# Prompt attention with masked maxima and one bank wait a head; the first up group's weight sums without waits on products; token sums in two parts

### Which function is being tuned?

```python
proj = x @ w_in
att = attend(q, k, v)          # prompt: causal softmax attention, 16 heads of 64, 4 KV heads
rw, ... = rwkv7_mix(...)       # recurrence; for the 8 requests from a stored state
mix = concatenate([att, rw], axis=-1) @ w_out
x1 = layer_norm(DN_ALPHA * x + mix, ln1_g, ln1_b)
u = x1 @ w_up                  # 2048 x 11264
gp, up = u[..., :D_FF], u[..., D_FF:]
h = silu(causal_conv(gp)) * up
y = layer_norm(DN_ALPHA * x1 + h @ w_down, ln2_g, ln2_b)
```

### What does the change do?

Prompt attention: the maximum becomes one VectorE operation that reads the scores in PSUM, adds a mask from SBUF, writes the scaled scores to SBUF (`PR`) and keeps the minimum of the negated values; PE's mask matmul and VectorE's multiplication go; the exponential reads SBUF and works in place; scores wait for the maxima of the head before; VectorE's maxima of the next head come right after a head's normalising, ahead of the output copy and `recur(1)`; ScalarE's exponentials and copies alternate; the transposes have one wait a head. First up group: three sums get buffers of their own (`FIRST`), so that GpSimd waits for no product; VectorE's token sums wait for all of GpSimd's; the last 7 of 18 token sums move between the joins of the first group. Around the start of the down projection the loads of weights are issued ahead of some stores and reloads, and a product, a token sum and the weight sums change place.

```diff
+        FIRST = [BIG[:, o:o + 4 * P].rearrange("p (k n) -> p k n", n=P) for o in (14208, 14720, 15232)]
...
# PE, prompt attention
-                        pe.wait_ge(S["pexp_ev"], 4 * n + k + 1)
-                        nc.tensor.matmul(ps[:, i, 0:(i + 1) * P], Q2[j][rows, f, i * P:(i + 1) * P], KC[j][rows, 0:(i + 1) * P],
-                                         start=True, stop=False, skip_group_check=True)
-
-                        nc.tensor.matmul(ps[:, i, i * P:(i + 1) * P], ident, const("causal"),
-                                         start=False, stop=True, skip_group_check=True).then_inc(S["sc_mm"], 1)
+                    if n:
+                        pe.wait_ge(S["max_ev"], 4 * n + k - 3)
+                    nc.tensor.matmul(ps[:, i, 0:(i + 1) * P], Q2[j][rows, f, i * P:(i + 1) * P], KC[j][rows, 0:(i + 1) * P],
+                                     start=True, stop=True).then_inc(S["sc_mm"], 1)
...
-                        pe.wait_ge(S["pt_ev"], 4 * n + a + 2)
+                    if a == 3:
+                        pe.wait_ge(S["pt_ev"], 4 * n + 4)
...
# ScalarE, prompt attention
+                nc.scalar.activation(x, x, ACT.Exp, bias=STAT[:, 4 + n % 2, i:i + 1], scale=-1.0,
+                                     accum_out=STAT[:, 6 + n % 2, i:i + 1]).then_inc(S["pexp_ev"], 1)
+            for k in range(4):
+                block_exps(0, k)
+            for n in range(16):
+                for a in range(4):
+                    if n < 15:
+                        block_exps(n + 1, a)
+                    act.wait_ge(S["pt_mm"], 4 * n + a + 1)
...
# VectorE, prompt attention
-                        nc.vector.tensor_reduce(STAT[:, 2 + b, i:i + 1], ps[:, i, 0:(i + 1) * P], AX, ALU.max).then_inc(S["att_chain"], 1)
-                        dve.wait_ge(S["att_chain"], 5 * n + k + 1)
-                        nc.vector.tensor_scalar(STAT[:, 4 + b, i:i + 1], STAT[:, 2 + b, i:i + 1], -SCALE, None, ALU.mult).then_inc(S["max_ev"], 1)
...
+            def masked_max(n):
+
+                if n >= 2:
+                    dve.wait_ge(S["pt_mm"], 4 * n - 4)
+                for k, i in enumerate(BLOCKS):
+                    dve.wait_ge(S["sc_mm"], 4 * n + k + 1)
+                    off = i * (i + 1) // 2 * P
+                    nc.vector.tensor_tensor_reduce(out=PR[n % 2][:, off:off + (i + 1) * P], in0=ps[:, i, 0:(i + 1) * P],
+                                                   in1=MASK[:, (3 - i) * P:4 * P], scale=-SCALE, scalar=3e38, op0=ALU.add, op1=ALU.min,
+                                                   accum_out=STAT[:, 4 + n % 2, i:i + 1]).then_inc(S["max_ev"], 1)
...
+                l.then_inc(S["pnorm_ev"], 1)
+                if n < 15:
+                    masked_max(n + 1)
+                if n and b == 0:
+                    output(n // 2 - 1)
+                recur(1)
...
# VectorE, token sums and joins of the first up group
             def token_parts():
 
+                dve.wait_ge(S["sum_ready"], UP_SUM + UP_SUMS)
                 nc.vector.tensor_tensor(UX[0], XB[4], XB[6], ALU.subtract).then_inc(S["t_ready"], 1)
...
+                dve.wait_ge(S["prod"], UP_PROD + 3)
                 nc.vector.tensor_tensor(UX[5], UX[9], UX[3], ALU.subtract).then_inc(S["t_ready"], 1)
...
-                nc.vector.tensor_tensor(UX[12], UX[0], XB[7], ALU.subtract).then_inc(S["t_ready"], 1)
-                nc.vector.tensor_tensor(UX[13], XB[4], UX[7], ALU.add).then_inc(S["t_ready"], 1)
...
                 nc.vector.tensor_tensor(UV[7], UV[4], UV[8], ALU.add).then_inc(S["u2_ev"], 1)
+                if g == 0:
+                    nc.vector.tensor_tensor(UX[12], UX[0], XB[7], ALU.subtract).then_inc(S["t_ready"], 1)
...
# VectorE, ahead of the down projection
-                    token_sums(0, (2, 3))
+                    token_sums(0, (2,))
...
-                if g == UP_GROUPS - 1:
-                    dve.wait_ge(S["prod"], seen + 17)
-                    weight_sums(0)
...
+            dve.wait_ge(S["prod"], DOWN_PROD - UP_PRODUCTS + 17)
+            weight_sums(0)
+            token_sums(0, (3,))
...
# GpSimd, first weight sums
-                pool.wait_ge(S["prod"], UP_PROD + 3)
                 nc.gpsimd.tensor_tensor(UA[10], UA[14], UA[12], ALU.add).then_inc(S["sum_ready"], 1)
...
-                pool.wait_ge(S["prod"], UP_PROD + 4)
-                nc.gpsimd.tensor_tensor(UA[0], up_raw("up", 2, 1), UA[1], ALU.add).then_inc(S["sum_ready"], 1)
+                nc.gpsimd.tensor_tensor(FIRST[0], up_raw("up", 2, 1), UA[1], ALU.add).then_inc(S["sum_ready"], 1)
...
-                pool.wait_ge(S["prod"], UP_PROD + 5)
-                nc.gpsimd.tensor_tensor(UA[1], UA[3], UA[16], ALU.add).then_inc(S["sum_ready"], 1)
+                nc.gpsimd.tensor_tensor(FIRST[1], UA[3], UA[16], ALU.add).then_inc(S["sum_ready"], 1)
...
```

More of the change, by code:

```diff
@@ L274, in hybrid_layer_kernel @@
         STAT = WORK[:, 3328:3392].rearrange("p (j k) -> p j k", k=4)
+        MASK = at("MASK", [P, 512], 19464)[:, :]
         W2D = W[:, :, :].rearrange("p a n -> p (a n)")
@@ L584, in _ @@
                         sp.wait_ge(S["prod"], DOWN_PROD + 7 * ((t - 4) // 2) + 7)
+                    w_lo, w_hi = (x.rearrange("p (k n) -> p k n", n=P) for x in slot(n, m))
+                    cols = slice((2 * pair + m) * P, (2 * pair + m) * P + P)
+                    sp.dma_start(w_lo, wdown_v[0, :, k0:k0 + kc, cols]).then_inc(w_landed[1 + t % 3], 16)
+                    sp.dma_start(w_hi, wdown_v[1, :, k0:k0 + kc, cols]).then_inc(w_landed[1 + t % 3], 16)
                     if t == 3:
@@ L591, in _ @@
                         reload(28, 5)
[L592 to L595, removed]
                 if n == 9:
@@ new lines, in head_scores @@
+            def head_scores(n):
+                f, e = divmod(n % 4, 2)
+                j = n // 4 % 2
+                rows = slice(e * 64, e * 64 + 64)
+                if n % 4 == 0:
+                    pe.wait_ge(S["stat_copy"], n // 4 + 1)
+                for k, i in enumerate(BLOCKS):
[3 more added lines that the diff above has]
+                                     start=True, stop=True).then_inc(S["sc_mm"], 1)
@@ new lines, in _ @@
+            head_scores(0)
+            for n in range(16):
+                e, j, b = n % 2, n // 4 % 2, n % 2
+                rows = slice(e * 64, e * 64 + 64)
+                if n < 15:
+                    head_scores(n + 1)
+                pe.wait_ge(S["pnorm_ev"], n + 1)
+                for a in range(4):
+                    if a == 3:
+                        pe.wait_ge(S["pt_ev"], 4 * n + 4)
+                    for i in range(a, 4):
+                        off = i * (i + 1) // 2 * P
+                        last = nc.tensor.transpose(ps[:, 4 + a % 3, (i - a) * P:(i - a + 1) * P], PR[b][:, off + a * P:off + (a + 1) * P], ident)
+                    last.then_inc(S["pt_mm"], 1)
+                if e == 0:
+                    pe.wait_ge(S["ao_ev"], n // 2 + 1)
+                for a in range(4):
+                    pe.wait_ge(S["pt_ev"], 4 * n + a + 4)
+                    toff = sum(4 - x for x in range(a)) * P
+                    last = nc.tensor.matmul(ps[rows, 7, a * P:512], VS[j][:, a], PT[b][:, toff:toff + (4 - a) * P],
+                                            start=a == 0, stop=a == 3, skip_group_check=True)
+                last.then_inc(S["ao_mm"], 1)
@@ L1212, in up_group @@
                 pe.wait_ge(S["part_ev"], parts - 2)
-                up_product(7, UA[10], XB[5], True)
+                up_product(7, UA[10] if g else FIRST[2], XB[5], True)
                 pe.wait_ge(S["sum_ready"], summed + 2)
@@ L1327, in _ @@
                 product(n, A, a11, b11, True)
+                if n == 0:
+                    pe.wait_ge(S["part_ev"], DOWN_PART + 2 * n + 1)
+                    product(n, A, a12, b21, False)
                 pe.wait_ge(*landed(n, 1))
@@ L1332, in _ @@
                 product(n, B, a22, t4, True)
-                pe.wait_ge(S["part_ev"], DOWN_PART + 2 * n + 1)
-                product(n, A, a12, b21, False)
+                if n:
+                    pe.wait_ge(S["part_ev"], DOWN_PART + 2 * n + 1)
+                    product(n, A, a12, b21, False)
                 pe.wait_ge(S["sum_ready"], DOWN_SUM + 4 * n + 1)
@@ L1515, in _, with block_exps @@
             nc.scalar.activation(QSW.rearrange("p f n -> p (f n)"), ps[:, 7, 0:256], ACT.Copy).then_inc(S["qsw_ev"], 1)
-            act.sem_inc(S["pexp_ev"], 4)
             act.sem_inc(S["pt_ev"], 3)
[L1519 to L1535, removed]
+            def block_exps(n, k):
+                i = BLOCKS[k]
+                act.wait_ge(S["max_ev"], 4 * n + k + 1)
+                off = i * (i + 1) // 2 * P
+                x = PR[n % 2][:, off:off + (i + 1) * P]
+                nc.scalar.activation(x, x, ACT.Exp, bias=STAT[:, 4 + n % 2, i:i + 1], scale=-1.0,
+                                     accum_out=STAT[:, 6 + n % 2, i:i + 1]).then_inc(S["pexp_ev"], 1)
```

(77 more changed lines are left out.)

### What did one profiled run look like?

The page is one execution under the profiler, slowest core; times in us unless marked ns, Lnnn a source line. Parts: engine busy times, 40 slices in busy tenths (PEclk is TensorE's granted clock), DMA queues, the critical chain, the costliest instruction groups (busy, mean ns, idle before and its releaser), DMA issues.

```text
span 3284.6 us, 52588 instructions
## 1 busy us (share of the span) xinstructions
PE 3101.2 (94%) x21032; PEld 2488.3 (76%) x21032; DVE 1856.7 (57%) x3295; ACT 701.4 (21%) x1618; POOL 298.7 (9%) x522
## 2 busy tenths in 40 slices
PE   8999899999978989989599999999999999999997
PEld 6888678887754566678488888888888878888885
DVE  4334466657976533315867667666766743454457
ACT  1000144432213433311222222222222210000012
POOL 0000011100000344413200000000000000000000
PEclk9999899999979999999799999999999999999998
DMA  5322100013210478760132333233223242423232
GB/s 162 89 79 77 31 11 10 10 40 79 77 33 1 139 225 255 240 218 16 56 120 79 109 120 106 83 123 120 90 98 123 69 162 73 158 84 86 75 92 78
DMA packets 371078, 319.65 MB, mean 97 GB/s; under 512 B 23673, under 2 KB 355942, under 8 KB 368408
## 3 DMA queue, kind: packets, MB, share of 16 engines
q1 hardware_dynamic: 356020, 274.73, 27.3%
q0 software_dynamic: 14816, 41.57, 3.9%
HBM read 293.48 MB, written 22.74 MB: 96 GB/s over the span
## 4 chain that ended last, share of the span: by engine, by line
PE 85%; DVE 6%; issue 3%; ACT 2%; DMA 1%; SPq 1%; POOLq 1%; POOL 0%; DVEq 0%; ACTq 0%
PE ps L1193 31%; PE ps L1180 16%; PE ps L680 10%; PE ps L775 7%; PE ps L670 5%; PE ps L1022 4%; PE ps L1161 4%; PE ps L1010 1%; PE ps L985 1%; SPq L477 1%; POOLq L407 1%; PE ps L1118 1%; PE ps L988 1%; PE ps L1079 1%; DMA W<-in_cache_k_dram 1%
## 5 line engine op out<-in xcount | busy, mean ns | idle before, releaser
L1193 PE MATMUL ps<-BIG,UA 128*128 128x272 f32 x2288 | 539.0, 392 | 0.9 <-DVE BIG L2289 0.9
L1193 PEld LDWEIGHTS ps<-BIG,UA 128*128 128x128 f32 x2288 | 434.6, 190 | 91.2 <-issue 1.7
L1193 PE MATMUL ps<-XT,UA 128*128 128x272 f32 x1408 | 333.5, 392 | 0.3 <-issue 0.3
L1193 PEld LDWEIGHTS ps<-XT,UA 128*128 128x128 f32 x1408 | 267.4, 190 | 55.8 <-issue 0.7
L1180 PE MATMUL ps<-BIG,W 128*128 128x272 f32 x896 | 218.3, 396 | 9.7 <-ACT UV L1695 5.0
L1180 PEld LDWEIGHTS ps<-BIG,W 128*128 128x128 f32 x896 | 171.5, 192 | 46.9 <-ACT UV L1695 5.4
L1180 PE MATMUL ps<-BIG,SUMD 128*128 128x272 f32 x800 | 192.7, 393 | 4.2 <-ACT S5B L1713 4.2
L670 PE MATMUL ps<-XT,W 128*128 128x272 f32 (+1 forms) x832 | 194.0, 394 | 1.7 <-ACT XT L1380 0.9
L670 PEld LDWEIGHTS ps<-XT,W 128*128 128x128 f32 (+1 forms) x832 | 153.7, 185 | 43.8 <-issue 4.9
L1180 PEld LDWEIGHTS ps<-BIG,SUMD 128*128 128x128 f32 x800 | 151.8, 190 | 36.5 <-issue 5.4
L1180 PE MATMUL ps<-TD,W 128*128 128x272 f32 x512 | 125.2, 392 | 0.0
(11 more groups left out here) (513 smaller groups left out, 5278.1 us busy)
## 6 DMA issues: line engine op xcount, KB each, us to landing
BIG<-in_w_up_dram SPq DMA_DIRECT2D x176, 512.0 KB, 5.6
W<-in_w_in_dram SPq DMA_DIRECT2D x38, 1024.0 KB, 5.8
W<-in_w_down_dram SPq DMA_DIRECT2D x64, 384.0 KB, 4.5
W<-in_w_down_dram SPq DMA_DIRECT2D x64, 320.0 KB, 4.0
W<-in_cache_k_dram SPq DMA_DIRECT2D x128, 128.0 KB, 3.4
W<-in_cache_k_dram POOLq DMA_DIRECT2D x128, 128.0 KB, 3.6
W<-in_cache_v_dram SPq DMA_DIRECT2D x128, 128.0 KB, 3.5
W<-in_cache_v_dram POOLq DMA_DIRECT2D x128, 128.0 KB, 3.6
```

What stands on the lines that cost most here:

```text
L1193: last = nc.tensor.matmul(ps[:, bank, 0:HALF], weights[:, k], x[:, k], start=start and k == 0, stop=k == 3, skip_group_check=not start)
```

### What were the times without the change?

| what | value |
|---|---|
| time, median of 3 runs (lowest to highest) | 3281.69 us (3281.35 to 3284.09) |
| the profiled execution: its time, its span | 3286.25 us, 3284.6 us |
| busy: PE / PEld / DVE / ACT / POOL | 3101.2 / 2488.3 / 1856.7 / 701.4 / 298.7 us |
| mean granted clock of PE | 0.972 |
| chain that ended last: PE / DVE / issue / ACT | 85% / 6% / 3% / 2% |
| PE waits in the first products of the up projection | 14.8 us (issue) and 13.0 us (ACT, L1649) |

### What was predicted before the run?

PE was taken to bound the kernel, waiting for a chain through VectorE and ScalarE in the two places the change touches. The terms 37 - 3 + 18 - 3 + 3 = 52 us less gave 3230 us, range 3212 to 3252.

### Faster or slower?

The kernel now needs 2.4% less time.

The changed kernel takes 3201.76 us (median; 3201.69 to 3205.2), the kernel before 3281.52 us beside it: ratio 0.9761, 95% interval 0.9749 to 0.9773, 79.8 us less. The forecast was 3230 us (3212 to 3252). The profiled execution has a span of 3203.5 us, 81.1 us less than before.

What follows compares the result with a forecast made beforehand.

Steps and rivals of the forecast that it cites:

- gave it 37 us: Prompt attention: a head falls from 9.57 to an estimated 7.2 us, 2.4 us less for 15 or 16 heads, 37 us.
- In prompt attention PE waits for a chain through VectorE and ScalarE.: Prompt attention: a head's maxima, exponentials, copies and V products run one after the other, with a 2.3 us recurrence step between.
- VectorE's own work is 6.0 us a head; with output copies and handovers 7.2 us.: Prompt attention after the change: reciprocal, normalisings, masked maxima and step, 0.18 + 1.54 + 1.97 + 2.29 us; 7.2 us estimated a head.
- The masked maximum costs what the reduction cost.: Prompt attention: each of a head's four masked maxima taken at the reduction's 493 ns, 1.97 us together.
- 3 us given back at the page loads of the attention that follows.: Page attention: it should start earlier by prompt attention's gain, but 3 us is lost there to its page loads.
- 18 us less, as fewer and faster token sums stand ahead of the first join: First up group: first join after eleven sums of 1.2 us, 13 us after the norm instead of 32, 18 us less.
- 3 us back, as the moved ones slow the joins: First up group: the seven sums moved behind the first join slow the group's joins, costing 3 us.
- The prediction read the last five of the 18 token sums before as fast: First up group before: ten token sums took about 2.27 us, the last five 1.20 us; slow ones fit GpSimd's ten waiting sums.
- Start of the down projection: 3 us less.: Start of the down projection: the change saves 3 us there.
- The way to a slower kernel that the prediction gave: Prompt attention: masked maximum at 1.5 us, over 10 us a head, attention loses 10 us; kernel 3292 us; slower 0.03.

### Why the time fell by 80 us and not by 52

The main cause is prompt attention: put into the old kernel alone, its part of the change takes 53 us off (3280.33 to 3227.27 us), and a head goes from 9.57 to 6.37 us on average. The prediction named that part as the largest, but gave it 37 us. The rest is the first group of the up projection (20.5 us between the same products) and the start of the down projection (8.8 us).

- *"In prompt attention PE waits for a chain through VectorE and ScalarE."* True before, but PE's own queue stood close behind the chain. A head of 9.17 us held 8.38 us of PE's queue (4.51 us of scores and mask matmuls, 1.57 us of transposes, 2.30 us of V products) and 0.79 us of waiting for ScalarE's copies. The mask matmuls stand in both: the chain goes from ScalarE's exponentials to its copies, PE's V products, the next scores with their masks, VectorE's maxima and the next exponentials. With the mask matmuls taken out of the old kernel alone, the kernel gained only 6 us: most heads without a recurrence step of VectorE went from 9.17 to 7.70 us, but in the others the step, 2.28 us ahead of the maxima, now stood in the chain. PE's wait for the copies rose from 14.6 to 32.6 us, and its clock fell behind the waits. With the mask matmuls put back into the new kernel, a head took 8.63 us with PE busy throughout, 36 us more, so the rest of the attention's change is worth only about 17 us without their removal (53 - 36; 16.6 us by the traces). Only both together give 53 us.
- *"VectorE's own work is 6.0 us a head; with output copies and handovers 7.2 us."* This is the step that failed: it set VectorE's work and the handovers end to end and took their sum for the head. After the change PE's queue sets the head: 2.35 + 1.60 + 2.39 = 6.34 us without a gap. VectorE works 5.43 us of that, not 6.0 (four normalisings took 1.27 us and four masked maxima 1.65 us, less than the sums of their means, as each overlaps the next), and waits 0.91 us. An output copy takes 0.60 us of such a wait, and a head with one is as long (1019.47 to 1025.81 us). Copy and step stay hidden because VectorE makes the maxima ahead of them: with only that order turned back, a head takes 7.78 us and the kernel 23 us more. The prediction left PE's queue out of its sum, although the mask matmul was in its rows as what the maxima waited for. Sixteen heads at 9.57 - 6.37 us are 51 us, not 37.
- *The masked maximum costs what the reduction cost.* Right: 491 against 493 ns.
- *3 us given back at the page loads of the attention that follows.* That stretch took 1.1 us more.
- *First up group: 18 us less, as fewer and faster token sums stand ahead of the first join, and 3 us back, as the moved ones slow the joins.* The first mechanism was right: putting all token sums ahead of the first join again cost 10.5 us, and making GpSimd's ten sums late again 11.7 us, by the traces. The net size was off, 20.5 us for 15. Nothing was given back, since PE waited only 0.42 us for the joins among the moved sums. What the prediction left out is the clock: before, the 16 matmul records behind the 13.0 us wait took 6.95 us at a granted clock of 0.55, after the change 3.90 us at 1.00. (The prediction read the last five of the 18 token sums before as fast; it was the last eight.) A token sum takes 2.27 us beside GpSimd's sums and 1.20 us without them, and GpSimd's sums take 2.2 to 2.3 us beside token sums and 1.3 to 1.8 us without. The Trainium skill (SBUF — State Buffer, "SBUF: two separate sides") says that a VectorE operation with two inputs in SBUF and a GpSimd operation that reads SBUF exclude each other at a shared pair of ports. The trace agrees that both engines lose time; that whole operations take turns is not shown here.
- *Start of the down projection: 3 us less.* 8.8 us less (4.5 us ahead of the first product, 4.3 us behind it). This is read from the two traces; no run undid this part alone. PE's waits there before:

```profile
PE ps L1180 <- ACT UV L1695: 5.0, 1, 5.0
PE ps L1180 <- DMA W<-in_w_down_dram: 2.3, 1, 2.3
```

and after:

```profile
PE ps L1178 <- ACT UV L1696: 0.5, 1, 0.5
PE ps L1178 <- ACT S1B L1710: 0.5, 1, 0.5
```

The waits went down by 6.3 us; the rest fits the clock again (36 records behind the 5.0 us wait took 11.08 us at a granted clock of 0.76, after the change the same 36 took 3.02 + 5.77 us at 1.00).

Against the sum, the misses are 16 us in attention (52.9 for 37), 2 us at the page loads, 5.5 us in the first group and 6 us at the down projection; they all lie on one side, 29 us. The way to a slower kernel that the prediction gave, a masked maximum of three times the reduction, did not occur.

What stays open: between the old kernel without mask matmuls (9.37 us a head) and the new one with the old order on VectorE (7.78 us) lie ScalarE's alternating exponentials and copies, the merged maximum, one wait instead of four in the transposes, and scores that wait for maxima instead of exponentials. The new kernel also runs its 16 heads in one loop where the old one stopped between two loops of eight: there two heads took 13.45 + 6.82 us, about 2 us more than two others. Which of these brings how much of the 1.6 us was not tried. One trace figure points to the alternation: VectorE's eight output copies waited 23.0 us for V products in the old kernel, and with the alternation only the last one waits, 4.1 us, also with the old order on VectorE.

### What carries over to other kernels?

Before a chain of handovers is shortened, add up the time of the busiest engine's own queue for one turn of the loop, and set it beside the chain: where the two are nearly equal, taking away one alone brings little (6 us for the mask matmuls, about 17 us for the rest), and the pair brings much more than the sum (53 us). In a loop over several in-order engines, put work that nobody waits for (an output copy, a step of another task) behind the instruction that releases the next engine, not ahead of it. And when a wait on the matrix engine goes away, count the slow clock behind it too: here it was some 3 us for each wait of 8 to 13 us.

### What did the runs show of the hardware?

- A short accumulating matmul behind each score block cost more than its own time: four pairs took 4.51 us. From start to start the mask matmuls took three times 0.42 us and once 0.32 us (1.58 us), and the four score blocks 2.93 us, against 2.35 us without masks between them.
- Behind a wait of PE the granted clock is lower for a while: 16 records in 6.68 us at a granted clock of 0.57 behind 8.44 us of waiting, and in 6.95 us at 0.55 behind 13.0 us, against 3.90 us at 1.00 without a wait. So most of such a stretch ran at the lower of the two levels, 1.2 GHz, and the rest at 2.4 GHz. The Trainium skill (TensorE: Matmul & The Clock Gate, "HAM oscillation — how this bites in real kernels") describes the like: matrix work behind a wait for transferred data starts at the lower level again.
- VectorE's add, scale, write and minimum in one operation out of PSUM took 491 ns on average beside 493 ns for the plain maximum, with 82 ns for reading its accumulator.
